# A state-space layer's first gate tile projected inside the chunk steps

**Trace summary.** How to read it: one execution, slowest core, us unless ns; L and a number is a source line. 1 busy time by engine, 2 the same in 40 slices (tenths; PEclk the granted TensorE clock), 3 DMA queues, 4 the chain that set the end, 5 groups by cost and what they waited for, 6 DMA issues and landing times.

```text
span 2032.6 us, 30535 instructions
## 1 busy us (share of the span) xinstructions
PE 1975.5 (97%) x10759; PEld 1570.2 (77%) x10759; DVE 1336.3 (66%) x2721; ACT 1062.1 (52%) x2578; POOL 1245.8 (61%) x823
## 2 busy tenths in 40 slices
PE   8999999999999999999998989899999999999998
PEld 4888877888887788877886868677777777777887
DVE  7547566475574765756646776797697597587553
ACT  5455455555455554544554255783674674585320
POOL 0556865867758677686673535574475476386572
PEclk8999999999999999999999999999999999999999
DMA  9111232222223222122225424464365365367531
GB/s 304 43 58 59 75 99 60 78 64 70 83 62 92 68 76 84 55 84 84 65 89 178 164 83 105 137 185 139 116 178 158 97 174 171 104 196 230 179 124 42
DMA packets 117591, 229.27 MB, mean 113 GB/s; under 512 B 22464, under 2 KB 55872, under 8 KB 117440
## 3 DMA queue, kind: packets, MB, share of 16 engines
q1 hardware_dynamic: 117440, 227.32, 36.9%
HBM read 199.42 MB, written 27.86 MB: 112 GB/s over the span
## 4 chain that ended last, share of the span: by engine, by line
PE 74%; POOL 9%; issue 5%; DVE 4%; ACT 4%; SPq 2%; DMA 2%; POOLq 0%; DVEq 0%; ACTq 0%
PE pp L683 26%; PE po L683 10%; PE pp_s L2438 10%; PE sp_ L746 4%; PE tp L756 4%; PE po L830 2%; POOL vv L2337 2%; POOL trunk L2347 2%; POOL w_lo_s L2048 2%; PE yo_p L2642 2%; PE pp_s L2642 2%; PE po L819 2%; PE st_p L2642 1%; PE fill L2642 1%; DMA w_raw_s<-in_b_w 1%
## 5 line engine op out<-in xcount | busy, mean ns | idle before, releaser
L683 PE MATMUL pp<-h_forms_hi,w_f 128*128 128x512 f32 x1576 | 516.1, 396 | 2.4 <-POOL w_f L572 2.4
L683 PEld LDWEIGHTS pp<-h_forms_hi,w_f 128*128 128x128 f32 x1576 | 296.2, 188 | 76.3 <-issue 8.1
L683 PE MATMUL pp<-h_forms_lo,w_f 128*128 128x512 f32 x788 | 307.5, 390 | 0.0
L572 POOL TENSOR_TENSOR w_f<-w_raw,w_f 128x512 fp32r<-128x512 f32 x154 | 199.0, 1310 | 154.4 <-ACT w_f L1026 154.4
L2438 PE MATMUL pp_s<-h_hi,w_hi_s 128*128 128x512 f32 x624 | 270.0, 433 | 9.8 <-DVE stage_s L3101 7.0
L1087 ACT ACTIVATE prob<-prob,mz 128x256 f32<-128x256 f32 (+2 forms) x384 | 169.9, 444 | 161.1 <-DVE mz L1334 161.0
L2438 PE MATMUL pp_s<-h_hi,w_lo_s 128*128 128x512 f32 x624 | 245.1, 393 | 0.0
L2438 PE MATMUL pp_s<-h_lo,w_hi_s 128*128 128x512 f32 x624 | 244.7, 392 | 0.0
L572 POOL TENSOR_TENSOR w_f<-w_f_raw,w_f 128x512 fp32r<-128x512 f32 x117 | 150.9, 1290 | 95.4 <-ACT w_f L1026 95.1
L683 PE MATMUL po<-h_forms_hi,w_f 128*128 128x512 f32 x632 | 209.3, 391 | 0.0
L683 PEld LDWEIGHTS pp<-h_forms_lo,w_f 128*128 128x128 f32 x788 | 148.3, 188 | 28.5
(11 more groups left out here) (564 smaller groups left out, 4417.6 us busy)
## 6 DMA issues: line engine op xcount, KB each, us to landing
w_raw<-in_a_w SPq DMA_DIRECT2D x80, 512.0 KB, 3.6
rw<-cum_rows SPq DMA_DIRECT2D x32, 1024.0 KB, 6.1
w_raw_s<-in_b_w SPq DMA_DIRECT2D x40, 512.0 KB, 4.5
ew<-exp_rows SPq DMA_DIRECT2D x64, 256.0 KB, 7.3
v<-in_ada_w SPq DMA_DIRECT2D x48, 256.0 KB, 3.0
qk<-merge_rows SPq DMA_DIRECT2D x42, 256.0 KB, 4.3
yT_b<-trunk SPq DMA_DIRECT2D x32, 256.0 KB, 2.3
stage_s<-yT_b SPq DMA_DIRECT2D x14, 512.0 KB, 4.7
```

The source lines that it names most:

```text
L572: return nc.gpsimd.tensor_tensor(out, x, hi.bitcast(F32), ALU.subtract)
L683: last = nc.tensor.matmul(bank, w[:, b], h[:, b], start=b == 0 and t == 0, stop=b == KS - 1 and t == 2)
```

**Old kernel.**

- median of 3 runs: 2038.86 us (2035.43 to 2040.41)
- the profiled execution: 2034.4 us, span 2032.6 us
- TensorE busy: 1975.5 us, 97% of the span
- VectorE busy: 1336.3 us, 66%
- ScalarE busy: 1062.1 us, 52%
- GpSimd busy: 1245.8 us, 61%
- TensorE on the chain that ended last: 74%
- TensorE idle from 1320 to 1760 us, by the view by stretch: 9.9 us
- TensorE waiting for the convolution, whole run: 7.0 us in 8 waits, the longest 1.4 us

**Computes.**

```python
proj = h @ w_in                                  # 1024 x 1024 times the columns of z, x, B, C, dt
z, xbc, dt_raw = split(proj)
xbc = silu(depthwise_conv5(xbc) + conv_b)
xs, bm, cm = split(xbc)                          # 4 groups: 512 columns of x, 128 of B, 128 of C
y = ssd_scan(xs, dt_f, a[0], bm, cm)             # 8 chunks of 128 tokens
y += flip(ssd_scan(flip(xs), flip(dt_b), a[1], flip(bm), flip(cm)))
y += d_skip * xs
y = rms_norm(y * silu(z), norm_w)
return y @ w_out
```

**Modification.** One z tile (two units, eight quarters) of each of the first three groups moves from the tail into the chunk steps: seven quarters a step, 56 in all, and three a round in the tail, 24 in all. It stands in the stream after the next group's first two x tiles, as units 4 and 5. Its two halves go through tanh on ScalarE and one VectorE instruction in step 3 and are kept in the places of x's chunks 0 and 1, which the scan has read by then; in the tail they gate y with one instruction each and not two. The convolutions, the splits of the weights and their loads get new places: ten units are convolved in the steps and two behind them, where it was eleven and one; four of them have the early place in a step.

```diff
...
                 + [c0 + SSM_INNER + (GROUPS + g) * NS])
     order = xbc(0)
     for g in range(GROUPS):
+        z = [(4 * g + i) * P for i in range(4)]
         if g < GROUPS - 1:
-            order += xbc(g + 1)
-        order += [(4 * g + i) * P for i in range(4)]
+            following = xbc(g + 1)
+            order += following[:2] + z[:1] + following[2:] + z[1:]
+        else:
+            order += z
     return order
 def conv_channels():
...
         UB = 2 * XB
         NU = 14
-        QPS = 6
-        UNIT_A = {2: 2, 4: 5, 6: 8}
-        UNIT_B = {0: 0, 1: 1, 2: 3, 3: 4, 4: 6, 5: 7, 6: 9, 7: 10}
+        QPS = 7
+        Z_EARLY = 2
+        UNIT_A = {2: 2, 4: 4, 5: 6, 7: 9}
+        UNIT_B = {0: 0, 1: 1, 2: 3, 4: 5, 5: 7, 6: 8}
         SILU = {2: 0, 3: 1, 5: 2, 6: 3, 7: 4}
-        SPLIT_EARLY = {0: 1, 4: 4}
-        SPLIT_MID = {1: 2, 2: 3, 5: 5, 6: 6}
-        SPLIT_TAIL = {0: 7, 2: 8, 4: 9, 6: 10}
+        SPLIT_EARLY = {0: 1, 5: 5, 6: 6, 7: 7}
+        SPLIT_MID = {1: 2, 2: 3, 3: 4}
+        SPLIT_TAIL = {0: 8, 3: 9, 6: 10}
+        Z_TAIL = {1: 2, 2: 3, 3: 4, 5: 5, 6: 6, 7: 7}
         SPLIT_LAST = {0: 1, 2: 2, 4: 3}
+        def place_of_unit(u):
+            return u if u < 4 else u + 2
+        def place_of_z(i):
+            return 4 + i if i < Z_EARLY else 12 + i
+        def z_kept(i):
+            return x[:, i, :]
         def z_of(u):
...
                     sp.dma_start(x_arr[m % 2], io["x1"][m]).then_inc(x_in[m % 2], 16)
                 def group(j, last):
-                    loads = {0: 2, 2: 3} if last else {0: 2, 1: 3, 3: 4, 4: 5, 5: 6, 6: 7}
+                    loads = {0: 2, 2: 3} if last else {0: 2, 1: 3, 2: 4, 3: 5, 5: 6, 6: 7, 7: 8}
                     sp.wait_ge(hb_out[0], 48 * j + 48)
                     for c in range(CH):
                         if c in loads:
...
                     wait(sp, "v_done", CH * j + CH)
                     load_fac(j + 1)
                     for i in range(8):
-                        if i % 2 == 0:
-                            load_w(sp, 10 * j + (XB + 8 + i // 2))
+                        if i % 3 == 0:
+                            load_w(sp, 10 * j + (XB + 9 + i // 3))
                         if 1 <= i <= 5:
                             keep_hb(j + 1, i - 1)
                         send(j, i)
...
                 state(0, 6)
                 def group(j, last):
-                    units, free = 20 * j + UB, UB * j + UB
+                    free = UB * j + UB
                     def quarter(q):
                         u = q // 4
...
                             if u < 2:
                                 wait(pe, "y_gated", 8 * j + (u - 1))
                             elif last:
-                                wait(pe, "z_done", u - 1)
+                                wait(pe, "z_done", Z_EARLY * LAST + (u - 1))
+                            elif u < 6:
+                                wait(pe, "pp_free", free + (u - 1))
+                            elif u < 8:
+                                wait(pe, "z_done", Z_EARLY * j + (u - 5))
+                            elif u < 16:
+                                wait(pe, "pp_free", free + (u - 3))
                             else:
-                                wait(pe, "pp_free", free + (u - 1))
+                                wait(pe, "y_gated", 8 * j + (u - 13))
                         ins = project(u % 2, 10 * j + (XB + u // 2), u // 2 % 2, u % 2, q % 4)
                         if last and q == 28:
...
                         quarter(QPS * c + 2)
                         quarter(QPS * c + 3)
                         outputs(j, c)
-                        quarter(QPS * c + 4)
-                        quarter(QPS * c + 5)
+                        for q in range(4, QPS):
+                            quarter(QPS * c + q)
                     if last:
                         return
                     for i in range(8):
-                        f = i // 2 + XB
-                        if i < 2:
-                            wait(pe, "pp_free", free + (11 + i))
-                        else:
-                            wait(pe, "y_gated", 8 * j + (i - 1))
-                        for part in range(2):
-                            project(i % 2, 10 * j + (XB + f), f % 2, i % 2, part)
+                        quarter(QPS * CH + 3 * i)
+                        quarter(QPS * CH + 3 * i + 1)
                         unstage(j + 1, i)
-                        for part in range(2, 4):
-                            project(i % 2, 10 * j + (XB + f), f % 2, i % 2, part)
+                        quarter(QPS * CH + 3 * i + 2)
                         if i:
                             state(j + 1, i - 1)
                         if i in (3, 5):
...
                         if (k, m) == (0, 1):
                             wait(pe, "u_done", CH * LAST + CH)
                         if (k, m) == (0, 2):
-                            wait(pe, "z_done", 8)
+                            wait(pe, "z_done", Z_EARLY * LAST + 8)
                         if k % KT == 0:
                             pe.wait_ge(y_lo_done, AT[(m, k // KT)] + 1)
                         out_products(m, k)
...
                         if u == UB - 2:
                             wait(act, "yo_full", CH * j + CH)
-                        centre(units + u, UB * j + (UB + u), u // 2, u % 2, pp[:, u % 2, :])
+                        centre(units + place_of_unit(u), UB * j + (UB + u), u // 2, u % 2, pp[:, u % 2, :])
                     def split(f):
                         split_hi(act, 10 * j + (XB + f), f % 2)
...
                         wait(act, "pp_full", units + (u + 1))
                         if u >= 2:
-                            wait(act, "z_done", u - 1)
+                            wait(act, "z_done", Z_EARLY * LAST + (u - 1))
                         nc.scalar.activation(th[:, u % 2, :], pp[:, u % 2, :], ACT.Tanh,
                                              scale=0.5).then_inc(S["z_tanh"], 1)
...
                         silu_half(7)
                         split_y(2)
                         return
+                    def tangent_z(i):
+                        wait(act, "pp_full", units + (place_of_z(i) + 1))
+                        nc.scalar.activation(th[:, i % 2, :], pp[:, i % 2, :], ACT.Tanh,
+                                             scale=0.5).then_inc(S["z_tanh"], 1)
                     conv_weights(j + 1)
                     for c in range(CH):
                         if c in UNIT_A:
                             middle(UNIT_A[c])
+                        if c == 3:
+                            tangent_z(0)
                         if c in SPLIT_EARLY:
                             split(SPLIT_EARLY[c])
                         if c == 2:
...
                             middle(UNIT_B[c])
                         if c + 1 < CH:
                             back(j, c + 1)
-                        if c > 1:
+                        if c == 3:
+                            tangent_z(1)
+                        if c > 1 and c in UNIT_B:
                             middle(UNIT_B[c])
                         if c in SPLIT_MID:
                             split(SPLIT_MID[c])
...
                         if c + 1 < CH:
                             exponentials(j, c + 1)
                     skip_weights(j + 1)
+                    middle(10)
                     for i in range(8):
                         if i == 0:
                             middle(11)
...
                             split(SPLIT_TAIL[i])
                         unstaged(j + 1, i)
                         if i == 0:
+                            wait(act, "z_done", Z_EARLY * (j + 1))
                             tanh(tile(5), 5)
+                        if i == 1:
                             wait(act, "silu_done", UB * j + 2 * UB)
-                        wait(act, "pp_full", units + UB + (i + 1))
-                        if i >= 2:
-                            wait(act, "y_gated", 8 * j + (i - 1))
-                        nc.scalar.activation(th[:, i % 2, :], pp[:, i % 2, :], ACT.Tanh,
-                                             scale=0.5).then_inc(S["z_tanh"], 1)
+                        if i in Z_TAIL:
+                            if Z_TAIL[i] >= 4:
+                                wait(act, "y_gated", 8 * j + (Z_TAIL[i] - 1))
+                            tangent_z(Z_TAIL[i])
                         if i in (3, 5, 7):
                             skip(j + 1, i // 2 - 1)
                         if i == 4:
...
                 both(0, 0)
                 steps0 = ch0.n
-                STEPS = 7 * XB + 8
+                STEPS = 7 * XB + 8 - Z_EARLY
                 def group(j, last):
                     ch = Chain(dve, S["v_step"], START["v_step"] + steps0 + STEPS * j)
...
                     def silu_z(u):
                         wait(dve, "z_tanh", 8 * j + (u + 1))
```

(50 more changed lines are left out.)

**Estimate beforehand.** TensorE was taken to bound both steps and tail. Late steps lose 2.2 to 3 us a group, early ones win about 1.5: 1.4 us a group net, 4 us in all, giving 2043 us, range 2033 to 2053 us.

**After the run.** Slower: a run takes 0.52% more time than it did.

The changed kernel took 2049.45 us (median of 5 runs, 2047.22 to 2054.61) against 2039.09 us for the kernel before on the same chip: ratio 1.0052, 95% interval 1.0033 to 1.0071, so 10.4 us slower. The forecast was 2043 us.

What follows compares the result with a forecast made beforehand.

Steps and rivals of the forecast that it cites:

- TensorE bounds steps and tail alike: Steps and tail: moved quarters take as long in either; only idle time can be won, 9.9 us over three groups.
- Convolution 7 stands ahead of step 5's own work: Late steps: VectorE needs 23 us plus 0.8, TensorE arrives after 20.4; a wait of some 3.4 us for convolution 9's bank.
- Convolution 10, now behind the steps: Start of the tail: this convolution adds about 1 us of wait.
- the 2.2 to 3 us forecast: Late steps, with convolution 10's wait at the tail: loss per group, against 2.16 us of idle time there before.
- the forecast of 1.4 us a group: Each changed group: net loss, late steps losing 2.2 to 3 us and early ones winning about 1.5; 4 us in all.
- The small waits of the early steps: Early steps: VectorE loses a 3.1 us convolution while steps grow by 11 us, so waits of about 1.5 us a group go.
- The sum counted waits at full clock: Late steps and tail: waits of some 3.4 and about 1 us were summed, with no term for the clock.

**Why the prediction was right in direction and too small.**

The prediction expected 2043 us, 4 us slower than before, and the kernel took 2049.45, 10.4 us slower. Slower by more than 0.3%, which is what came, had a chance of 0.37, a little less than no change within 0.3% (0.39).

The main cause: in two steps of each group VectorE's convolution stands where its projection, or the scan work ahead of it, makes it late, and TensorE, which has two banks for the projection, waits for it: 18.9 us in three groups where it was 7.0. Behind some of those waits TensorE's clock fell to its lower level (0.50, 1.2 GHz), which cost about another 4 us in the profiled execution. With the two convolutions moved to other places in VectorE's order, and nothing else altered, the waits for the convolution fell to 5.1 us and the kernel took 2033.1 us against 2036.4 us for the kernel before on that chip (ratio 0.9980, 0.9969 to 0.9991).

- *TensorE bounds steps and tail alike, so moving quarters wins at most idle time.* Right but for 1.3 us of busy time. TensorE's busy time in the three groups is 455.9 us before, 457.0 after and 454.7 with the two convolutions moved; seven quarters make a step of 13.46 us (the last matmuls of the outputs of two steps start at 1507.63 and 1521.09 us) where 13.5 was computed. With the two convolutions moved the three groups took 3.3 us less than before: 2.1 us of the 11.4 us of idle time there, and the 1.3 us of busy time.
- *Convolution 7 stands ahead of step 5's own work, but its projection ends only after that step's outputs, so convolution 9 comes 3.4 us late.* Right, with its size: VectorE was idle for 4.12 us ahead of convolution 7, and TensorE waited 3.60 us in each group for the bank of convolution 9. With convolution 7 behind the step's own work the wait was 0.8 to 0.9 us and the kernel came level with the one before (2038.99 us, ratio 1.0002).
- *Convolution 10, now behind the steps, costs about 1 us at the start of the tail.* Right: 0.68, 0.70 and 1.17 us. Together with the step above, and less the 6.3 us of waits that the late steps of the three groups had before, that is 2.4 us a group, within the 2.2 to 3 us forecast. The working itself gives 2.24 (3.4 + 1 - 2.16), or 2 us in all after the gain in the early steps; the forecast of 1.4 us a group leans on the upper end, 3, for which it has no row.
- *The small waits of the early steps vanish in the longer steps, a gain of 1.5 us a group.* This step failed, and its sign with it: the early steps lost about 1.0 us a group. The old waits went, but they had been 1.2 us in groups 1 and 2 (1.0 for the convolution, 0.2 for the outputs) and nothing in group 0. And the early z unit, the first half of the moved z tile, begins with the third quarter of step 2, ahead of that step's outputs; the unit that stood at its place before began behind them. It needs the bank that convolution 2 frees, and convolution 2 stood behind 4.4 us of decay weights and an assembly: waits of 1.31, 2.11 and 2.07 us. The sum looked at VectorE's load over the whole step and not at the time by which that one quarter needs its bank. With convolution 2 alone moved one step ahead these waits were gone, and waits of at most 0.54 us were left in the early steps; with convolution 7 moved already, moving convolution 2 as well took the kernel from 2038.99 to 2033.11 us.
- *The sum counted waits at full clock.* The term for the clock was missing. Behind the 3.6 us waits the granted clock fell to 0.50 (1.2 GHz) in two groups of three, and the quarter and outputs behind took 5.09 and 5.95 us, not 3.51: 4.0 us in that profile. In another profile of the same kernel it fell behind all three, and behind both waits of 2.1 us in step 2 too, and its three groups took 482.6 us, not 478.2. With matmuls that nothing uses put into both waits, which ends no convolution earlier, the kernel took 2045.26 us against 2051.06 us on one chip. The intervals of the two ratios (1.0022 to 1.0049, 1.0041 to 1.0088) still touch, so 5.8 us is the clock's likely size and not a firm one. The trace of that kernel shows the clock held at 1.00 at each filled place; how often it falls in the changed kernel varies from run to run, with a mean between 0.987 and 0.993.

The accounts agree but for about 3 us: the waits for the convolution grew by 11.9 us and the clock took 4.0, the other waits, for the decay weights and ahead of the outputs, fell by 1.7, which makes 14.2, and the groups lengthened by 10.9. TensorE's busy time at full clock must be some 3 us shorter; 1.3 us of that shows in the kernel with the convolutions moved, and where the rest lies was not found. That shorter busy time stood nowhere in the forecast either and hid part of the two misses, so that the time fell as near to the forecast as it did is in part luck.

The Trainium skill's page "Perfetto Trace Analysis", section "Identifying Performance Opportunities", says that the same gap repeating on the engine that should be saturated can mean that there is not enough SBUF or PSUM for the next tile. The trace has such a gap, 3.60 us in all three groups, and it is a wait for a PSUM bank; here the same two banks came close to sufficing (waits of at most 0.85 us) once the instruction that frees one stood elsewhere.

**What to carry to other kernels.**

Where more work is put into a pipeline of engines with fixed order, follow each unit: when its input ends, where the instruction that frees its buffer stands, and by when the unit after the next needs that buffer. An engine's load over a step, even a falling one (VectorE went from 90% to 74% in the late steps), says nothing of that. An idle gap right ahead of the late instruction, here 4.12 us, points at order and not at load, and the same work in another order then shows which it is: here the wait fell from 3.6 to at most 0.9 us. And a wait of TensorE can be paid twice, as the ones of 2.1 and 3.6 us were here in some runs, so look at the granted clock behind it.

**What the runs showed of the hardware.**

The granted clock fell behind waits as short as 2.1 us, and not each time: 0.79 over 8 us behind the 2.06 us wait that ended at 1492 us of one profile of the changed kernel, 1.00 behind the 2.11 us wait at the same place of the other:

```profile
1492.00:1496.00 4.00, 4.00 (x38) 3.50 (x38) 3.86 (x7) 2.45 (x8) 2.95 (x2) 1.00 1.03 261
```

At the lower level (0.50) a 128x512 matmul started every 0.42 to 0.43 us (from 1561.72 to 1563.42 us), at the upper one every 0.227 us (nine in a row from 1715.72 to 1717.76 us). The Trainium skill's page "TensorE: Matmul & The Clock Gate", section "Wait — 56ns, not 53.3ns?", gives 426.7 and 215.7 ns for 512 columns; the trace agrees on the first; on the second it is some 5% longer, and the measured figure is the one that counts here. Eight decay-weight instructions of VectorE took between 2.18 and 6.43 us in one and the same profile of the changed kernel, 4.39 to 4.42 us ahead of each late convolution 2; what lengthened them was not tried.
